# One encoder kernel, five places: a router on unscaled rows, a search in two halves, a projection block moved among the scores, other buffers for the next sequence, and the last squares on another engine

**Trace summary.** How to read it: one execution, slowest core, us unless ns; L and a number is a source line. 1 busy time by engine, 2 the same in 40 slices (tenths; PEclk the granted TensorE clock), 3 DMA queues, 4 the chain that set the end, 5 groups by cost and what they waited for, 6 DMA issues and landing times. The chain is left out here.

```text
span 2653.3 us, 31931 instructions
## 1 busy us (share of the span) xinstructions
PE 2374.3 (89%) x11570; PEld 1665.7 (63%) x11570; DVE 1670.7 (63%) x2838; ACT 1385.5 (52%) x2601; POOL 227.1 (9%) x198
## 2 busy tenths in 40 slices
PE   5998889988499999999979988898875999999993
PEld 2565666556367777777736565655654777777772
DVE  1547645575478777778634566536646877777875
ACT  0326433354277777777422454325424777777771
POOL 0000000000001101111000001000000110111102
PEclk8899989999699999999979999899986999999997
DMA  9403121300379999999990301303015999999994
GB/s 404 210 2 126 48 95 45 127 17 28 154 293 371 379 371 377 382 372 374 362 387 1 127 25 41 123 1 128 33 67 209 352 379 371 377 384 370 373 366 150
DMA packets 54282, 583.85 MB, mean 220 GB/s; under 512 B 6094, under 2 KB 6094, under 8 KB 22864
## 3 DMA queue, kind: packets, MB, share of 16 engines
q1 hardware_dynamic: 36288, 514.87, 47.4%
q0 software_dynamic: 14384, 54.36, 6.9%
q10 hardware_dynamic: 3456, 12.58, 1.3%
HBM read 544.04 MB, written 39.85 MB: 220 GB/s over the span
## 5 line engine op out<-in xcount | busy, mean ns | idle before, releaser
L969 DVE TENSOR_TENSOR ring_r<-ring,w_hi 128x1024 fp32r<-128x1024 f32 x640 | 742.8, 1219 | 46.5 <-ACT w_hi L598 46.5
L598 ACT ACTIVATE w_hi<-ring 128x1024 fp32r<-128x1024 f32 x640 | 616.1, 1046 | 0.0
L1330 PE MATMUL bank<-w_hi,x_lo 128*128 128x512 f32 x768 | 302.1, 393 | 0.0
L1320 PE MATMUL bank<-ring,hT 128*128 128x512 f32 x512 | 234.5, 601 | 3.5 <-issue 1.8
L1138 PE MATMUL bank<-ring,hT 128*128 128x512 f32 x512 | 228.2, 599 | 0.0
L537 ACT ACTIVATE pbuf<-pbuf,smin 128x256 f32<-128x256 f32 (+2 forms) x192 | 118.2, 616 | 194.2 <-DVE smin L807 193.8
L1341 PE MATMUL bank<-w_hi,hid_hi 128*128 128x512 f32 x512 | 206.9, 404 | 0.0
L1342 PE MATMUL bank<-ring_r,hid_hi 128*128 128x512 f32 x512 | 201.6, 394 | 0.0
L1343 PE MATMUL bank<-w_hi,hid_lo 128*128 128x512 f32 x512 | 201.1, 393 | 0.0
L611 ACT ACTIVATE hT<-bank,mods 128x64 f32<-128x64 f32 x512 | 158.5, 427 | 33.7 <-PE bank L1301 33.7
L1138 PEld LDWEIGHTS bank<-ring,hT 128*128 128x128 f32 x512 | 97.2, 193 | 110.4 <-issue 109.2
(11 more groups left out here) (188 smaller groups left out, 4082.2 us busy)
## 6 DMA issues: line engine op xcount, KB each, us to landing
ring<-in_w_gate SPq DMA_DIRECT2D x64, 2048.0 KB, 11.0
ring<-in_w_up SPq DMA_DIRECT2D x64, 2048.0 KB, 11.0
ring<-in_w_down SPq DMA_DIRECT2D x64, 2048.0 KB, 9.6
ring<-in_w_ada SPq DMA_DIRECT2D x24, 2048.0 KB, 23.5
ring<-in_w_in SPq DMA_DIRECT2D x16, 2048.0 KB, 24.3
ring<-in_w_out SPq DMA_DIRECT2D x8, 2048.0 KB, 9.9
residual<-X POOLq DMA_DIRECT2D x16, 512.0 KB, 3.0
normed<-xn POOLq DMA_DIRECT2D x16, 512.0 KB, 3.5
```

Source lines behind the costliest of these rows:

```text
L598: act.activation(w_hi[at % HI][:, :, :], ring[j][:, kk:kk + 2, :], ACT.Copy).then_inc(hi_ready, 1)
L969: dve.tensor_tensor(ring_r[j][:, kk:kk + 2, :], ring[j][:, kk:kk + 2, :], full(w_hi[at % HI][:, :, :]), ALU.subtract).then_inc(lo_ready, 1)
L1320: ins = pe.matmul(out, hT[q % 2][:, k, :], ring[j][:, k, :], start=(k == 0), stop=False)
L1330: ins = pe.matmul(out, lo, high, start=False, stop=(k == KT - 1))
```

**Timings so far.**

| | us |
|---|---|
| median of 3 runs (2654.84 to 2656.72) | 2655.65 |
| the profiled execution, its own time | 2655.11 |
| its span from the first to the last instruction | 2653.3 |
| PE busy (share of the span) | 2374.3 (89%) |
| VectorE busy | 1670.7 (63%) |
| ScalarE busy | 1385.5 (52%) |
| mean granted clock of TensorE | 0.945 of full |

**Task.**

```python
def encoder_layer(x, c, ...):
    sh1, sc1, gt1, sh2, sc2, gt2 = split(silu(c) @ w_ada + b_ada, 6)
    hn = rmsnorm(x, g_mix) * (1 + sc1) + sh1
    x = x + gt1 * token_mixers(hn, w_in, ...)      # one projection, three kinds of heads, one output projection
    hn = rmsnorm(x, g_ffn) * (1 + sc2) + sh2
    return x + gt2 * expert_choice_ffn(hn, ...)

def expert_choice_ffn(hn, w_router, w_gate, w_up, w_down):
    aff = softmax(hn @ w_router)                    # 512 tokens x 16 experts
    gate, idx = top_k(aff.T, 64)                    # each expert picks 64 of the 512 tokens
    xe = hn[idx]
    ye = (silu(xe @ w_gate) * (xe @ w_up)) @ w_down * gate
    return zeros.at[idx].add(ye)
```

**Change tried.** The router's product is taken on X itself: X is transposed, copied out by one ScalarE instruction a half (`turn_0`, `turn_1`), multiplied with weights that carry the scale (`router_s`), and the row's norm factor and the shift's product (`shift`, once per attention, 8 products with the modulation as a broadcast stationary operand) come in with the copy to `aff`. This takes the norm out of the way of the transposes and moves them and the router one or two slots forward. The search runs on 128 rows of 256 tokens (two halves of each expert's row), and eight small instructions merge the halves; its buffers lie in `pbuf`, so it no longer waits for the normed rows' write. Block 3 of the last tile goes to bank 7 and to slot 0, behind the first two scores, and the last tile's transposes to slots 3 to 5; the gate goes to slots 7 to 9. `turn_qk(i-1)` goes behind the first block of tile i. The rotation of B's heads is done for six heads at once, the rotation of A's keys stands behind the issue of the power. Tiles 1 to 3 swap two buffers, so that tile 1 of the next sequence is prepared earlier. At the end ScalarE squares, and g_final is loaded during the last expert. In the core of the diff "..." marks what is left out.

```diff
-AFTER += [(33, "norm"), (34, "normed"), (35, "normed_0"), (37, "normed_1"), (38, "router_0"), (39, "router_1")]
+AFTER += [(33, "norm"), (34, "normed"), (34, "turn_0"), (35, "turn_1"), (36, "router_0"), (37, "router_1")]
...
-NEXT = [(66, "next_norm_0"), (68, "next_turn_0"), (70, "next_mod_0"), (74, "next_lo_0"), (81, "next_00"), (82, "next_01"),
-        (83, "next_norm_1"), (84, "next_10"), (84, "next_hi_2"), (85, "next_11"), (86, "next_turn_1"), (86, "next_lo_2")]
+NEXT = [(66, "next_norm_0"), (68, "next_turn_0"), (70, "next_mod_0"), (74, "next_lo_0"), (75, "next_norm_1"), (77, "next_turn_1"),
+        (81, "next_00"), (82, "next_01"), (83, "next_10"), (83, "next_mod_1"), (83, "next_hi_2"), (84, "next_hi_3"), (84, "next_lo_2"),
+        (85, "next_11")]
...
+START = (("last",), ("copy_3",), (), ("turn_qk_2",), ("turned_2", "turn_qk_0"), ("turned_0", "turn_qk_1"), ("turned_1",), ("gate_columns",),
+         ("gate_rows",), ("gate_copy",), ("shift",))
...
+        tile_h = [hT_0, hT[0], hT[1], hT[0]]
...
+                    if q == LAYERS * EXPERTS - 1:
+                        pool.wait_ge(piece_done, PIECES * q + LAST_PIECE[1])
+                        pool.dma_start(g_last, g_final.rearrange("(a n) -> a n", a=1).to_broadcast([P, D])).then_inc(final_in, 16)
...
+                def copies_c(i):
+                    out = bank[5 if i < TILES - 1 else 7]
...
+                act.activation(stat[:, 31:32], neg_half[:, 0:1], ACT.Exp)
...
-                        for k4 in range(4):
-                            kk = 4 * half + k4
-                            ins = act.activation(hT[1][:, kk, :], bank[7][:, k4 * P:(k4 + 1) * P], ACT.Identity,
-                                                 scale=mods[:, M_SC2 + kk, s:s + 1],
-                                                 bias=mods[:, M_SH2 + kk, s:s + 1])
-                        ins.then_inc(side_free, 1)
...
+                        act.activation(hT[1][:, 4 * half:4 * half + 4, :], bank[7][:, :].rearrange("p (a b) -> p a b", a=4),
+                                       ACT.Copy).then_inc(side_free, 1)
...
                         act.wait_ge(x_out, it * 64 + (16 * i + 16))
+                        act.wait_ge(xn_new, TILES * it + i + 1)
...
+                act.activation(squares_of[t], last[t], ACT.Square, scale=D ** -0.5, accum_out=stat[:, t:t + 1]).then_inc(squared, 1)
...
+                    rotate(nat[:, 1024:1152].rearrange("p (a b d) -> p a b d", a=1, d=HD),
+                           bank[3][:, 0:128].rearrange("p (a b d) -> p a b d", a=1, d=HD), ca, 2, 32,
+                           flat[:, 512:640].rearrange("p (a b d) -> p a b d", a=1, d=HD)).then_inc(proj_read_v, 1)
...
-                    chain.add(rotate(nat[:, 512:768].rearrange("p (j g d) -> p g j d", j=2, g=2),
-                                     xb[:, 0:256].rearrange("p (g j d) -> p g j d", g=2, j=2), cb, 4, 16,
-                                     flat[:, 512:768].rearrange("p (a b d) -> p a b d", a=2, d=HD)))
-                    chain.add(rotate(nat[:, 1152:1280].rearrange("p (a b d) -> p a b d", a=1, d=HD),
-                                     xb[:, 256:384].rearrange("p (a b d) -> p a b d", a=1, d=HD), cb, 2, 16,
-                                     flat[:, 512:640].rearrange("p (a b d) -> p a b d", a=1, d=HD)))
...
+                    turn3 = sq.rearrange("p (h d) -> p h d", d=HD)
+                    for o in range(0, HD, 32):
+                        for lo, hi in ((o, o + 16), (o + 16, o)):
+                            sin = cb[:, HD + lo:HD + lo + 16].unsqueeze(1).to_broadcast([P, 6, 16])
+                            ins = dve.tensor_tensor(turn3[:, :, lo:lo + 16], xb3[:, :, hi:hi + 16], sin, ALU.mult)
+                    chain.add(ins)
+                    chain.add(dve.tensor_tensor(xb3, xb3, cb[:, 0:HD].unsqueeze(1).to_broadcast([P, 6, HD]), ALU.mult))
+                    to_q = nat[:, 512:768].rearrange("p (j g d) -> p g j d", j=2, g=2)
+                    for g in range(2):
+                        dve.tensor_tensor(to_q[:, g], xb3[:, 2 * g:2 * g + 2, :], turn3[:, 2 * g:2 * g + 2, :], ALU.add)
+                    chain.add(dve.tensor_tensor(nat[:, 1152:1280].rearrange("p (h d) -> p h d", d=HD), xb3[:, 4:6, :],
...
+                        dve.tensor_tensor(router_s[:, :, :], router[:, :, :],
+                                          mods[:, M_SC2:M_SC2 + 8, s:s + 1].to_broadcast([P, KT, EXPERTS]), ALU.mult)\
+                            .then_inc(router_ready, 1)
+                        dve.wait_ge(side_full, len(SIDE) * it + SIDE[kind, i])
+                        dve.tensor_copy(shift[:, :], bank[7][:, 0:EXPERTS]).then_inc(side_free, 1)
...
-                        chain.add(dve.tensor_tensor(X[i][:, cols], X[i][:, cols], xn[:, cols], ALU.add))
-                        if half:
-                            dve.sem_inc(x_new, 1)
+                        dve.tensor_tensor(X[i][:, cols], X[i][:, cols], xn[:, cols], ALU.add).then_inc(x_new, 1)
...
-                dve.wait_ge(xn_out, 64 * SEQS * (layer + 1))
...
+                scores = hT[0][:, 0:2, :].rearrange("p a b -> p (a b)")
...
+                    ins = dve.max_index(found[:, 8 * r:8 * r + 8], top, scores)
...
+                dve.tensor_copy(late[:, CAP:2 * CAP], sel[64:128, 2 * CAP - 1:CAP - 1:-1])
+                chain.add(ins)
+                chain.add(dve.tensor_copy(sel[:, 0:CAP], found))
+                chain.add(dve.tensor_scalar(late[:, 0:CAP], sel[64:128, CAP - 1::-1], float(half), None, ALU.add))
+                dve.tensor_tensor(pick_b, late[:, CAP:2 * CAP], sel[0:64, CAP:2 * CAP], ALU.is_gt)
+                chain.add(dve.tensor_tensor(late[:, 0:CAP], late[:, 0:CAP], sel[0:64, 0:CAP], ALU.subtract))
+                dve.tensor_tensor(sel[0:64, CAP:2 * CAP], late[:, CAP:2 * CAP], sel[0:64, CAP:2 * CAP], ALU.max)
+                chain.add(dve.tensor_tensor(late[:, 0:CAP], late[:, 0:CAP], pick_b, ALU.mult))
+                dve.tensor_tensor(sel[0:64, 0:CAP], sel[0:64, 0:CAP], late[:, 0:CAP], ALU.add).then_inc(route_ready, 1)
...
-                    dve.tensor_tensor_reduce(xn[:, :] if t % 2 else nat[:, 0:D], last[t], last[t], 1.0 / D, EPS,
-                                             ALU.mult, ALU.add, stat[:, t:t + 1]).then_inc(var_ready, 1)
+                    dve.wait_ge(squared, t + 1)
+                    dve.tensor_scalar(stat[:, t:t + 1], stat[:, t:t + 1], EPS, None, ALU.add).then_inc(var_ready, 1)
...
+                            if (i, ch) != (TILES - 1, 3):
+                                project(layer, s, i, ch)
+                        if i and ch == chunks(i)[0]:
                             turn_qk(i - 1)
-                turn_qk(TILES - 1)
...
+                            if k == 2:
+                                pe.wait_ge(proj_read_v, 8 * (it + 1))
+                            if k == 8:
+                                pe.wait_ge(qk_copied, 12 * it + 10)
+                            if k == 16 * (TILES - 1):
+                                pe.wait_ge(qk_copied, 12 * (it + 1))
...
+                        pe.wait_ge(gate_ready, gates[0])
+                        for kk in range(KT):
+                            ins = pe.matmul(bank[7][:, 0:EXPERTS], mods[:, M_SH2 + kk, s:s + 1].to_broadcast([P, P]),
+                                            router[:, kk, :], start=(kk == 0), stop=(kk == KT - 1))
+                        ins.then_inc(side_full, 1)
...
-                        pe.wait_ge(xn_new, TILES * it + i + 1)
+                        pe.wait_ge(x_new, 2 * TILES * it + 2 * i + half + 1)
...
-                            ins = pe.transpose(bank[7][:, a * P:(a + 1) * P], xn[:, o:o + P], ident)
+                            ins = pe.transpose(bank[7][:, a * P:(a + 1) * P], X[i][:, o:o + P], ident)
...
+                    if kind == "last":
+                        project(layer, s, TILES - 1, 3)
+                    if kind in ("turn_qk_0", "turn_qk_1", "turn_qk_2"):
+                        turn_last(int(kind[-1]))
...
-                    ins = pe.transpose(bank[0][0:64, t * P:(t + 1) * P], aff[:, t, :, :].rearrange("p s e -> p (s e)"), ident)
+                    rows, cols = slice(64 * (t // 2), 64 * (t // 2) + 64), slice(P * (t % 2), P * (t % 2) + P)
+                    ins = pe.matmul(bank[0][rows, cols], aff[:, t, :, :].rearrange("p s e -> p (s e)"), ident, start=True, stop=True)
```

More of the change, by code:

```diff
@@ L99, in schedule @@
         out.append(("slot", k // 16, k))
-        if 4 <= k <= 6:
-            out.append((("gate_columns", "gate_rows", "gate_copy")[k - 4], 0, k))
+        if k < len(START):
+            out += [(name, 0, k) for name in START[k]]
         for i in range(TILES):
@@ L106, in schedule @@
     return out
-SIDE_ITEMS = ("merged_0", "merged_1", "out_03", "out_13", "normed_0", "normed_1", "router_1")
-SIDE = {}
+SIDE_ITEMS = ("merged_0", "merged_1", "out_03", "out_13", "turn_0", "turn_1", "router_1")
+SIDE = {("shift", 0): 1}
 for _kind, _i, _k in schedule():
```

(29 more changed lines are left out.)

110 lines of the change are left out of this document (62 added, 48 removed).

**Effect.** Faster: a run takes 1.7% less time than it did.

The changed kernel takes 2608.77 us (median of 4 runs, 2607.95 to 2610.34) against 2655.24 for the kernel before: a ratio of 0.9829, interval 0.9812 to 0.9846. Forecast were 2610 and a range of 2588 to 2633. The profiled execution took 2607.95 (span 2606.1), 47.2 us less in its span.

| where | forecast, us | measured, us |
|---|---|---|
| part 1, the search with the copy ahead of it, two layers | 9.0 | 9.5 |
| part 2, from the last output product to that copy, two layers | 5.6 | 8.3 |
| part 3, from the last expert's product to the end | 9 | 7.2 |
| part 4, from the last tile's block 0 to `out_00` of tile 0, four places | 6 | 15.2 |
| part 5, tiles 0 and 1, to `out_00` of tile 2, eight places | 4.8 | 1.2 |

What follows compares the result with a forecast made beforehand. PE, the busiest engine, was taken as the bound, so its waits are where time can come from. Terms 9.0 + 5.6 + 9 + 6 + 4.8 + 11.6 - 0.8 = 45.2 us off 2655.11 gave 2609.9, median 2610; range 2588 to 2633.

Steps and rivals of the forecast that it cites:

- part 1: Search for the chosen tokens: instructions on 256 instead of 512 columns save 4.5 us a layer, 9.0 in all.
- part 2: Last output product to the search: the wait for the normed rows' write goes, 2.8 us a layer, 5.6 in all.
- part 3: Program's end: squares on ScalarE, g_final loaded under the last expert, 1.8 us a tile; 9 us gained (6 to 12.8).
- part 4: Start of the scores: idle time filled, less `shift` and ScalarE's copies, 1.5 us an attention, 6 over four.
- part 5: Tiles' ends: 4.8 us at tiles 0 and 1, 11.6 at tile 2, -0.8 at the passage to sequence 1.
- The write of X: Way into the search: the exponential waits for this transfer to land and so starts 1.9 us earlier than before.
- `shift` costs its passes: Slot 10 of the scores: 16 passes of the router's shape cost PE 1.9 us an attention.
- the second turn waits for ScalarE: Ends of tiles 0 and 1: PE's strict queue waits 1.4 us for the copy of X's first half.
- The cover of the rotation: Last tile: PE has block 0, scores and block 3, some 13.3 us, while VectorE rotates, done at 10.2.
- At most the 4.3 us of idle time are filled: Last tile's projection up to slot 12: the gain is capped by PE's idle 4.3 us an attention.
- ScalarE's 1.8 go, and 0.4 of the wait for the norm: Tile 2's end, where the chain sets the pace: 2.2 us gained in sequence 1, 3.6 in sequence 0.
- all their idle time: Rival, chance 0.22: tiles' ends give all idle time, `turn_1` never waits; 19 us more, 2591.

Runs made afterwards that it cites:

- the ungated version: Changed kernel with ScalarE's wait for X's write ahead of the exponential kept only in sequence 0: 2598.28 us (0.9773).
- kept busy: Kernel before, with 12 PE passes that nobody reads ahead of the scores of slots 2 and 4, nothing of the change: 2653.68 us (0.9985).
- the light ends: Changed kernel with three quarters of X's transposes and of the router's products left out, order, waits and copies kept: 2596.11 us (0.9777).

**Why the prediction held, and where its sizes were off.**

The time came out because part 4's error (9.2 too small) and part 5's (10.2 too large) cancel; the mechanisms of these two were not as forecast.

**Right, with its mechanism.** The search costs what columns cost (part 1: 9.5 for 9.0). The write of X came next in the way to it, to a tenth of a microsecond, and the ungated version shows it by being 10 us faster still. Part 2's 8.3 instead of 5.6 is the eight passes, put at 2.1 and measured at 1.13, and in layer 1 a later write of the normed rows before the change. The rotation is hidden, `shift` costs its passes, and the second turn waits for ScalarE, 1.2 for the 1.4 put. The cover of the rotation rested on 5.6 us for block 3 "by the same rate": that is not block 0's rate (7.03 for 16 products would give 10.5 for 24), but the trace has 5.8.

**Part 4 was too small by its clock.** "At most the 4.3 us of idle time are filled" was the step that failed: it counted idle time and held the clock still, although the row itself had 0.96. At the full clock the stretch is 51.2 us in the kernel before (kept busy) and 49.1 in the changed one, 2.1 an attention or 8.5 in all, near the 6 put. The other 6.7 of 15.2 are that in these two traces the changed kernel has less of the low clock there: 50.2 us at 0.97 in two of the four attentions and 49.1 at 1.00 in the others, where the kernel before is 1.4 to 2.5 above its 51.2 in all four.

**Part 5 was too large, by VectorE's written order.** "ScalarE's 1.8 go, and 0.4 of the wait for the norm" left out VectorE's queue: `router_1` two slots earlier puts the copy to `aff` ahead of the last tile's heads. Tiles 0 and 1 gained nothing by the change: the 1.2 of the table come from one place, the end of tile 1 in layer 1, which took 19.0 us at a clock of 0.91 before where its three like took 17.5 at 1.00. With the router one slot later the ends of tiles 0 and 1 gain 0.6 in the mean, as put, and tile 2's 4.7 and 6.1 us in sequence 0 (3.6 put) and 1.7 and 2.7 in sequence 1 (2.2 put), in part by the clock. So the sizes were about those of a kernel without this knot. The rival "all their idle time" did not come, but the reason given against it, that VectorE is at work without a break, was misread: VectorE is busy for 13.0 of 19.1 us in the row itself, and the light ends became shorter with VectorE's work unchanged.

**Part 3 was 1.8 too large.** The period came out (1.71 for 1.8), though as a mean of 1.3, 1.7 and one 2.5 behind a load. The first scaling starts 2588.38 - 2573.04 = 15.3 us after the last product, where 2627.2 - 2613.05 = 14.15 was put: ScalarE issues loads until 13.0 us after it, not 12.0. And from the start of the last scaling to the end it is 5.8 us where it was 4.3, because the stores queue. By the Trainium skill ("SBUF — State Buffer", section "Who interferes with whom") scaling and power would have taken turns, by the prediction's estimate 1.84 or more a tile; the trace shows less: 1.71 to 1.73 where one power follows a scaling, 1.27 to 1.30 where two powers had been finished in a row.

In "the rest" the modulation of layer 1 is 2.2 us shorter, and 1.6 of them are its last 16 products, in the kernel before and in the changed one:

```profile
1370.18 3.57 PE L1079 MATMUL bank<-con,pbuf 128*128 128x2 f32 x16
...
1352.34 1.95 PE L1131 MATMUL bank<-con,pbuf 128*128 128x2 f32 x16
```

They run at a granted clock of 0.50 and of 1.00. Both traces without the change have 3.57 here, all twelve with it 1.95; this is no chance of one profile, and no term of the prediction.

What stays open: why the granted clock falls behind one gap and not behind another that is as long, and why it has risen earlier in this modulation. No run undoes the search in halves or the exchanged buffers alone; their sizes are read from the two traces.

**What to carry to other kernels.**

When an item of a hand-written order is moved forward, look on every engine at what it now stands ahead of: here one copy that waits, put one slot too early, cost 12 us (with what the clock made of it). A wait that only guards a buffer should stand behind what others wait for, and before it is left where it is one should ask whether the guarded thing is used at all on that path. Idle time of PE in a chain need not be a reserve, and it is no cost of its own length alone either: what the clock does behind it belongs to the sum. And when a sum comes out, its terms should still be measured one by one: here two of them were off by 9 and 10 us.

**What the runs showed of the hardware.**

Passes that nobody reads made the stretch around them shorter: 12 more on PE took 1.2 to 1.7 us off the end of tile 2, at a granted clock of 0.94 to 0.96 for 0.72 to 0.78, and up to 2.5 us off the start of the scores (1.00 for 0.94). Eight products with the identity took 1.13 us, where four transposes of the same 128 columns took 1.06. Stores of 512 KB took 4.1 to 7.0 us from issue to landing where loads and earlier stores kept the transfers full, and 2.6 where they did not.
